# Matmuls by whole blocks, routing every 42 blocks, and gates from tile 100 on

## The chip, the cores and the metric

The kernel runs on one core of a Trainium2 chip. The metric is the device time of one launch in microseconds, the median of three runs.

## The reference

Two transformer blocks over 256 tokens of width 2048, in fp32. The change acts in the expert layer (PEER) of the first: every token is compared with two sets of keys, picks 16 of 16384 experts in each of 8 heads, and mixes them.

```python
q = (hf @ w_q).reshape(t, PEER_HEADS, 2, PEER_HALF)
s1 = jnp.einsum('thd,nd->thn', q[:, :, 0], sk[0]); s2 = ...
v1, i1 = lax.top_k(s1, 16); v2, i2 = lax.top_k(s2, 16)
...
experts = row * PEER_NKEYS + col
gates = jax.nn.softmax(cs, axis=-1)
a = jax.nn.gelu(jnp.einsum('chkd,cd->chk', expert_u[ec], hc))
w = (gc * a)
out = jnp.einsum('chk,chkd->cd', w, expert_v[ec])
```

## The kernel before

All weights are streamed from HBM in blocks of 128 x 1024 fp32 (512 KB). ScalarE copies each block rounded to fp32r (`hi`, two buffers), VectorE makes the rest (`lo = raw - hi`), and TensorE multiplies by both halves: a high pass has 512 columns (both halves of the tokens), a low pass 256. The experts are done densely: the first table (`w_u`, 128 tiles of two blocks) gives an activation of every expert for every token, kept in `GALL` for 192 tokens, and the second table (`w_v`, 256 blocks) is multiplied by activation times gate. Beside the query blocks (`w_qp`, 32 blocks) and the first table, VectorE does the top-16 routing, in slots of one block each, head pair by head pair; GpSimd scatters the gates of each head into a dense array in HBM (32 indirect DMAs a head), waits for all to land, and reads the array back in groups of four tiles. VectorE multiplies group n into `GALL` in `gate(n)`: the first `EARLY_GROUPS` groups one per tile during the last tiles of the first table, the others during the second table. The remaining 64 tokens are done in the second table by gathering their expert rows. Each engine takes its instructions in order, so a wait in `gate` also holds back the `lo` of the blocks behind it.

Of the kernel before, what the change touches and what calls it, by code (L numbers as in the profile page):

```python
# [20 lines left out]
P = 128  # L21
# [10 lines left out]
W = 512  # L32
# [20 lines left out]
FIRST = {}  # L53
# [14 lines left out]
TAIL_STEPS = H_PEER * TOPK // 2  # L68
TAIL_PARTS = 2 * TAIL_STEPS
TAIL_BATCH, TAIL_AHEAD = 8, 16  # L70
EARLY_GROUPS, EARLY_SLOTS = 20, 5
EARLY_TILE = N_EXPERT_TILES - EARLY_GROUPS
V_ORDER = [252, 254, 253, 255]
ROW_SLOTS = 3
# [3 lines left out]


ROUTE_TILES = 88  # L80
ROUTE_PAIR, ROUTE_NEXT, ROUTE_ASK = 33, 50, 27


def route_slot(g, step):
# [17 lines left out]
QP_BANKS = [(0, 1, 6, 7), (2, 3, 4, 5)]  # L102
# [34 lines left out]
def qp_tile(k):  # L137

    return 2 * HOME_QP[k // 2] + k % 2
# [20 lines left out]
def build(nc, a, out, x2_dram, gates_dram):  # L160
    with ExitStack() as ctx:
# [3 lines left out]
        def sem(name):  # L165
            return ctx.enter_context(nc.semaphore(name))
# [164 lines left out]
        bank = [ctx.enter_context(nc.psum_tensor(f"bank{b}", [P, 512], F32)) for b in range(8)]  # L331
# [9 lines left out]
        hi_ready = sem("hi_ready")  # L341
        lo_ready = sem("lo_ready")
        block_used = sem("block_used")
# [365 lines left out]
        def _(pe):  # L709
# [287 lines left out]
            def beside_qp(slot):  # L997

                if slot in (13, 21, 29, 37):
                    qp_scores(slot // 8 - 1)  # L1000
                if slot == 13:
                    pe.wait_ge(tm_ready, ready.next())
                    for t in range(2):
                        mm = pe.transpose(bank[7][:, t * P:t * P + P], REP[:, t], ident[:, :])
                    mm.then_inc(rstd_turned, 1)
# [4 lines left out]
            def high_by_tokens(acc, h_, s, k, first):  # L1010

                pe.matmul(acc[:, :], h_[:, s], xt[:, qp_tile(k)].rearrange("p w t -> p (w t)"), start=first, stop=False)  # L1012

            def low_by_tokens(acc, l_, s, k, last):

                return pe.matmul(acc[:, 0:T], l_[:, s], xt_hi[:, qp_tile(k)], start=False, stop=last)  # L1016

            for c in range(4):
                for q in range(8):
                    b = FIRST["w_qp"] + 8 * c + q  # L1020
                    if c == 0:
                        feed(q)
                        pe.wait_ge(turn_out, first_h2 + q + 1)
                        if q == 0:
                            pe.wait_ge(chunk_out, FIRST_CHUNK["w_qp"] - 1)
                    if c == 1 and q == 0:
                        pe.wait_ge(chunk_out, FIRST_CHUNK["w_qp"])
                        pe.wait_ge(turn_out, turns.n)
                    if c >= 2 and q == 0:
                        pe.wait_ge(qpt_out, 4 * (c - 1))  # L1030
                        pe.wait_ge(score_out, 2 * (c - 1))
                        pe.wait_ge(rstd_taken, 1)
                    h_, l_ = hi[b % 2], lo[b % 2]
                    for kk in range(2):
                        parts = [slice(kk * W + n * P, kk * W + n * P + P) for n in range(4)]
                        pe.wait_ge(hi_ready, 2 * b + kk + 1)
                        for n in range(4):
                            high_by_tokens(bank[QP_BANKS[c % 2][n]], h_, parts[n], 2 * q + kk, q == 0 and kk == 0)
                        pe.wait_ge(lo_ready, 2 * b + kk + 1)
                        for n in range(4):  # L1040
                            mm = low_by_tokens(bank[QP_BANKS[c % 2][n]], l_, parts[n], 2 * q + kk, q == 7 and kk == 1)
                        mm.then_inc(block_used, 1)
                    beside_qp(8 * c + q)

            def expert_u(j, i):
                g = FIRST_CHUNK["w_u"] + j
                if i is None and j < 2:
                    pe.wait_ge(qpt_out, 4 * 3)
                else:
                    pe.wait_ge(added, j - 1 if i is None else i * 4 + (j - 1))  # L1050
                for q in range(2):
                    b = FIRST["w_u"] + 2 * j + q
                    h_, l_ = hi[b % 2], lo[b % 2]
                    for half in range(2):
                        there = 2 * b + half + 1
                        tiles = range(4 * half, 4 * half + 4)
                        pe.wait_ge(hi_ready, there if i is None else i * 16 + there)
                        for kk in tiles:
                            high_by_tokens(bank[6 + g % 2], h_, slice(kk * P, kk * P + P), 8 * q + kk, 8 * q + kk == 0)
                        pe.wait_ge(lo_ready, there if i is None else i * 16 + there)  # L1060
                        for kk in tiles:
                            mm = low_by_tokens(bank[6 + g % 2], l_, slice(kk * P, kk * P + P), 8 * q + kk,
                                               8 * q + kk == 15)
                        mm.then_inc(block_used, 1)
                    if i is None:
                        beside_qp(32 + 2 * j + q)

            for j in range(ROUTE_TILES):
                expert_u(j, None)
# [33 lines left out]
            for k in range(4):  # L1103
                j, q = divmod(V_ORDER[k], 2)
# [615 lines left out]
        def _(dve):  # L1720
# [10 lines left out]
            def split(b, i=None, per=0, width=BLOCK, parts=2):  # L1731

                if i is None and b >= N_BLOCKS:
                    return
                s, d = RAW_SLOT[b], b % SPLIT_SLOTS
                for part in range(parts):
                    there = 2 * b + (2 // parts) * (part + 1)
                    dve.wait_ge(hi_ready, there if i is None else i * (2 * per) + there)
                    c = slice(part * width // parts, (part + 1) * width // parts)
                    dve.tensor_tensor(lo[d][:, c], raw[s][:, c], hi[d][:, c].bitcast(F32), ALU.subtract)\  # L1740
                       .then_inc(lo_ready, 2 // parts)
# [59 lines left out]
            def gain_pair(name, g, j):  # L1801

                n = turns.next()
                dve.wait_ge(turn_hi, n_hi.next())
                for e in range(2):
                    k = 2 * home(name, j) + e
                    ins = dve.scalar_tensor_tensor(out=xt_lo[:, k], in0=bank[4 + n % 2][:, e * T:e * T + T],  # L1807
                                                   scalar=gain[:, g + 2 * j + e:g + 2 * j + e + 1],
                                                   in1=xt_hi[:, k].bitcast(F32), op0=ALU.mult, op1=ALU.subtract)
                ins.then_inc(turn_out, 1)  # L1810
# [537 lines left out]
            def beside_route(slot):  # L2348

                while at_step[0] < 4 and route_slot(*at_step) <= slot:  # L2350
                    at_step[:] = next(route)

            for slot in range(32):
                split(FIRST["w_qp"] + 1 + slot)
                if slot in LATE["h2"]:
                    gain_pair("w_out", G_H2, LATE["h2"][slot])
                beside_qp(slot)
                beside_route(slot)

            def add_u(j, i=None):  # L2360

                acc = bank[6 + (FIRST_CHUNK["w_u"] + j) % 2]
                dst = u_low[j % 2]
                dve.wait_ge(low_out, j + 1 if i is None else i * 4 + (j + 1))
                dve.tensor_tensor(dst, acc[:, 0:T], dst, ALU.add).then_inc(u_sum, 1)
                dve.wait_ge(u_sum, j + 1 if i is None else i * 4 + (j + 1))
                dve.tensor_tensor(dst, dst, rstd_row[:, :], ALU.mult).then_inc(added, 1)

            dve.wait_ge(x2_saved, 16)
            for b in range(2 * ROUTE_TILES):  # L2370
                split(FIRST["w_u"] + 1 + b)
                if b and b % 2 == 0:
                    add_u(b // 2 - 1)
                beside_qp(32 + b)
                beside_route(32 + b)

            with dve.Fori(0, (EARLY_TILE - ROUTE_TILES) // 4) as i:
                for n in range(8):
                    split(FIRST["w_u"] + 1 + 2 * ROUTE_TILES + n, i, 8)
                    if n % 2 == 0:  # L2380
                        add_u(ROUTE_TILES - 1 + n // 2, i)
            for j in range(EARLY_TILE, N_EXPERT_TILES):
                split(FIRST["w_u"] + 1 + 2 * j)
                add_u(j - 1)
                split(FIRST["w_u"] + 2 + 2 * j)
                gate(j - EARLY_TILE)

            def low_weights(j):
# [45 lines left out]
            for j in range(N_EXPERT_TILES):  # L2434
                b = FIRST["w_v"] + 2 * j + 1
# [11 lines left out]
                n = j // GATE_GROUP + 1  # L2447
# [412 lines left out]
```

## Time and profile before

| | before |
|---|---|
| median of 3 runs | 2906.97 us (2904.36 to 2909.07) |
| the profiled execution | 2914.22 us, span 2912.4 us |
| TensorE busy | 2875.4 us (99%) |
| VectorE busy | 2185.7 us (75%) |
| ScalarE busy | 1601.7 us (55%) |
| GpSimd busy | 788.1 us (27%) |
| HBM traffic | 651.59 MB, mean 224 GB/s |

Busy times are those of the whole span; stages differ. Times inside the span are counted from its start. The query blocks and the first table lie at about 670 to 1484 us, the second table at about 1484 to 2093 us. TensorE's busy time covers pipelined matmuls, whose ends are modelled, so the number of matmuls in a window tells its pace.

### The profile page before, as it was taken

The numbers are of one execution on the slowest core, as the hardware profiler recorded it, in microseconds if no ns is written. First come the engines' busy times: TensorE is split into PE (matmuls) and PEld (weight loads), VectorE is DVE, ScalarE is ACT, GpSimd is POOL, SyncE is SP. The second block draws the span as 40 slices with busy tenths as digits, with TensorE's granted clock in tenths as the row PEclk, the third lists the DMA queues.
The fourth block names the chain that finished last, engine by engine and source line by source line (L and its number), as shares of the span: only waits on it lengthen the run. The fifth ranks groups of instructions, "written<-read, shape, count | busy, mean of one in ns | idle before, by whom it ended". The sixth has DMA issues, their size and how long they took to land.

```text
span 2912.4 us, 43586 instructions
## 1 busy us (share of the span) xinstructions
PE 2875.4 (99%) x14190; PEld 2418.6 (83%) x14190; DVE 2185.7 (75%) x3943; ACT 1601.7 (55%) x3209; POOL 788.1 (27%) x524
## 2 busy tenths in 40 slices
PE   8999999999999999999989999999999999999999
PEld 7888888888888888888878888877788888888887
DVE  5568778756888888866768888888867686578865
ACT  5445564555566565655545555555654345556654
POOL 0000000000067777776045556654100000000000
PEclk9999999999999999999999999999999999999999
DMA  7786555466577778788879999999766566653355
GB/s 250 256 258 223 165 168 165 160 189 206 180 194 195 195 194 193 190 197 236 263 233 342 368 356 376 360 376 333 250 199 192 159 183 186 194 182 122 116 167 180
DMA packets 216878, 651.59 MB, mean 224 GB/s; under 512 B 51568, under 2 KB 60528, under 8 KB 215632
## 3 DMA queue, kind: packets, MB, share of 16 engines
q1 hardware_dynamic: 150064, 539.89, 57.6%
q0 software_dynamic: 57136, 105.26, 12.8%
q10 hardware_dynamic: 9520, 4.50, 0.5%
q8 instruction: 80, 1.31, 0.2%
q14 instruction: 78, 0.64, 0.1%
HBM read 628.47 MB, written 21.07 MB: 223 GB/s over the span
## 4 chain that ended last, share of the span: by engine, by line
PE 91%; DVE 4%; DMA 2%; POOL 1%; issue 1%; ACT 0%; SPq 0%; DVEq 0%; ACTq 0%; POOLq 0%
PE bank L1012 18%; PE bank L749 14%; PE bank L753 14%; PE bank L750 14%; PE bank L1016 9%; PE bank L1092 3%; PE bank L1093 3%; PE bank L1087 3%; PE bank L1088 3%; PE bank L1089 3%; PE bank L720 1%; DMA hall<-in_w_v,hall 1%; DVE lo L1740 1%; PE bank L816 1%; POOL hall L575 1%
## 5 line engine op out<-in xcount | busy, mean ns | idle before, releaser
L1256 ACT ACTIVATE hi<-raw 128x512 fp32r<-128x512 f32 (+1 forms) x1810 | 1122.2, 631 | 1094.1 <-PE bank L753 601.5
L1740 DVE TENSOR_TENSOR lo<-raw,hi 128x512 fp32r<-128x512 f32 (+2 forms) x1671 | 1204.8, 735 | 539.1 <-ACT hi L1256 526.7
L749 PE MATMUL bank<-hi,xt 128*128 128x512 f32 (+1 forms) x1924 | 765.1, 398 | 0.6 <-DVE xt L1807 0.6
L750 PE MATMUL bank<-hi,xt 128*128 128x512 f32 (+1 forms) x1924 | 749.3, 390 | 0.0
L1012 PE MATMUL bank<-xt,hi 128*128 128x512 f32 x2304 | 629.2, 394 | 0.0
L753 PE MATMUL bank<-lo,xt 128*128 128x512 f32 (+1 forms) x1924 | 593.3, 390 | 1.3 <-DVE lo L1740 1.2
L559 POOL DMA_INDIRECT gates_scratch<-picked,place x256 | 418.4, 1635 | 269.4 <-DVE picked L2301 160.7
L1012 PEld LDWEIGHTS bank<-xt,hi 128*128 128x128 f32 x2304 | 393.8, 189 | 52.8
L753 PEld LDWEIGHTS bank<-lo,xt 128*128 128x128 f32 x1924 | 361.2, 188 | 79.8 <-DVE lo L1740 3.6
L749 PEld LDWEIGHTS bank<-hi,xt 128*128 128x128 f32 x1924 | 363.2, 189 | 71.3 <-DVE xt L1807 1.3
L750 PEld LDWEIGHTS bank<-hi,xt 128*128 128x128 f32 x1924 | 363.5, 189 | 69.9
L1016 PEld LDWEIGHTS bank<-xt,lo 128*128 128x128 f32 x2304 | 353.5, 189 | 49.1
L1016 PE MATMUL bank<-xt,lo 128*128 128x256 f32 x2304 | 366.5, 281 | 0.0
L570 POOL DMA_INDIRECT hall<-in_w_v,hall x128 | 213.9, 1671 | 258.2 <-DVE hall L2412 225.2
L1092 PE MATMUL bank<-lo,w_both 128*128 128x512 f32 x512 | 201.8, 394 | 14.9 <-DVE lo L1740 14.9
L1087 PE MATMUL bank<-hi,w_both 128*128 128x512 f32 x512 | 201.0, 393 | 1.3 <-issue 1.3
L1088 PE MATMUL bank<-hi,w_both 128*128 128x512 f32 x512 | 200.9, 392 | 0.0
L1093 PE MATMUL bank<-lo,w_both 128*128 128x512 f32 x512 | 200.9, 392 | 0.0
L1089 PE MATMUL bank<-hi,w_both 128*128 128x512 f32 x512 | 200.5, 392 | 0.0
L1256 ACT ACTIVATE hi<-hall 128x512 fp32r<-128x512 f32 x232 | 134.0, 624 | 111.6 <-PE bank L1093 111.5
L2412 DVE SCALAR_TENSOR_TENSOR hall<-hall 128x1024 f32<-128x1024 f32 x128 | 163.6, 1281 | 18.6 <-DMA hall<-in_w_v,hall 18.0
L1740 DVE TENSOR_TENSOR lo<-hall,hi 128x1024 fp32r<-128x1024 f32 x116 | 141.8, 1222 | 34.2 <-ACT hi L1256 34.1
(262 smaller groups left out, 2274.2 us busy)
## 6 DMA issues: line engine op xcount, KB each, us to landing
raw<-in_w_u SPq DMA_DIRECT2D x256, 512.0 KB
raw<-in_w_v SPq DMA_DIRECT2D x140, 512.0 KB
raw<-in_w_ein SPq DMA_DIRECT2D x128, 512.0 KB
hall<-in_w_v SPq DMA_DIRECT2D x116, 512.0 KB, 6.4
raw<-in_w_oin SPq DMA_DIRECT2D x72, 512.0 KB
raw<-in_w_att SPq DMA_DIRECT2D x64, 512.0 KB
raw<-in_w_gate SPq DMA_DIRECT2D x64, 512.0 KB
raw<-in_w_out SPq DMA_DIRECT2D x32, 512.0 KB
```

The lines of the kernel that those rows point to most:

```text
L559: gp.indirect_dma_start(cells, bass.IndirectOffsetOnAxis(ap=place[0:n, c:c + 1], axis=0), picked[0:n, c:c + 1], None, compute_op=ALU.add). ...
L749: pe.matmul(acc[t], xh[t], h_[:, s], start=first, stop=False)
L750: pe.matmul(acc[t], xl[t], h_[:, s], start=False, stop=False)
L753: mm = pe.matmul(acc[t], xh[t], l_[:, s], start=False, stop=last)
L1012: pe.matmul(acc[:, :], h_[:, s], xt[:, qp_tile(k)].rearrange("p w t -> p (w t)"), start=first, stop=False)
L1016: return pe.matmul(acc[:, 0:T], l_[:, s], xt_hi[:, qp_tile(k)], start=False, stop=last)
L1087: pe.matmul(acc[n][0], w_first[0], h_[:, s[n]], start=first, stop=False)
L1088: pe.matmul(acc[n][0], w_first[1], h_[:, s[n]], start=False, stop=False)
L1092: pe.matmul(acc[n][0], w_first[0], l_[:, s[n]], start=False, stop=last)
L1093: pe.matmul(acc[n][1], w_rest, l_[:, s[n]], start=False, stop=last).then_inc(block_used, 1)
L1256: act.activation(hi[d][:, c], raw[s][:, c], ACT.Copy).then_inc(hi_ready, 2 // parts)
L1740: dve.tensor_tensor(lo[d][:, c], raw[s][:, c], hi[d][:, c].bitcast(F32), ALU.subtract)\
```

## The change

Three things change. In the query blocks and the first table TensorE does all high passes of a block and then all low passes, and waits for `lo` once per block; VectorE makes `lo` there in one instruction of 1024 columns and not in two of 512. A head pair is routed every 42 blocks and not every 50. And 28 groups of gates (112 tiles) and not 20 are multiplied in during the first table, from tile 100 on and not from 108; four groups and not twelve are left to the second.

```diff
-EARLY_GROUPS, EARLY_SLOTS = 20, 5
+EARLY_GROUPS, EARLY_SLOTS = 28, 5
 EARLY_TILE = N_EXPERT_TILES - EARLY_GROUPS
...
-ROUTE_PAIR, ROUTE_NEXT, ROUTE_ASK = 33, 50, 27
+ROUTE_PAIR, ROUTE_NEXT, ROUTE_ASK = 33, 42, 27
...
 (expert_u, TensorE; the query blocks likewise)
-                    for half in range(2):
-                        there = 2 * b + half + 1
-                        tiles = range(4 * half, 4 * half + 4)
-                        pe.wait_ge(hi_ready, there if i is None else i * 16 + there)
-                        for kk in tiles:
-                            high_by_tokens(bank[6 + g % 2], h_, slice(kk * P, kk * P + P), 8 * q + kk, 8 * q + kk == 0)
-                        pe.wait_ge(lo_ready, there if i is None else i * 16 + there)
-                        for kk in tiles:
-                            mm = low_by_tokens(...)
-                        mm.then_inc(block_used, 1)
+                    there = 2 * b if i is None else i * 16 + 2 * b
+                    for kk in range(8):
+                        if kk % 4 == 0:
+                            pe.wait_ge(hi_ready, there + kk // 4 + 1)
+                        high_by_tokens(bank[6 + g % 2], h_, slice(kk * P, kk * P + P), 8 * q + kk, 8 * q + kk == 0)
+                    pe.wait_ge(lo_ready, there + 2)
+                    for kk in range(8):
+                        mm = low_by_tokens(...)
+                        if kk % 4 == 3:
+                            mm.then_inc(block_used, 1)
...
 (VectorE, query blocks and first table)
-                split(FIRST["w_qp"] + 1 + slot)
+                split(FIRST["w_qp"] + 1 + slot, parts=1)
...
-                split(FIRST["w_u"] + 1 + b)
+                split(FIRST["w_u"] + 1 + b, parts=1)
...
             for j in range(EARLY_TILE, N_EXPERT_TILES):
-                split(FIRST["w_u"] + 1 + 2 * j)
+                split(FIRST["w_u"] + 1 + 2 * j, parts=1)
                 add_u(j - 1)
-                split(FIRST["w_u"] + 2 + 2 * j)
+                split(FIRST["w_u"] + 2 + 2 * j, parts=1)
                 gate(j - EARLY_TILE)
```

The scatters, the readback and the multiplication themselves are not changed:

```python
            # GpSimd
            for h in range(H):
                if h:
                    gp.wait_ge(scattered, 16 * 2 * TOPK * h)
                gp.wait_ge(routed, h // 2 + 1)
                for t in range(2):
                    n = P if t == 0 else DENSE - P
                    for k in range(TOPK):
                        gp.indirect_dma_start(cells, ..., picked[0:n, c:c + 1], None, compute_op=ALU.add).then_inc(scattered, 16)
...
            gp.wait_ge(scattered, 16 * 2 * TOPK * H)
            for n in range(EARLY_GROUPS):
                take_gates(n)
...
            # VectorE
            def gate(n):
                dve.wait_ge(gates_in[gate_slot(n)], 16 * gate_round(n))
                dve.wait_ge(chunk_out, FIRST_CHUNK["w_u"] + GATE_GROUP * (n + 1))
                g = GALL[:, GATE_GROUP * n:GATE_GROUP * n + GATE_GROUP]
                dve.tensor_tensor(g, g, GATE_IN[gate_slot(n)], ALU.mult).then_inc(gated, 1)
```

## Rows read from the trace of the kernel before

**Rows 1.** Windows: busy us (instructions) of PE, PEld, DVE, ACT, POOL; clock; DMA share; GB/s.

```profile
1300.00:1400.00 100.00, 100.00 (x571) 87.36 (x570) 65.29 (x113) 57.99 (x126) 52.44 (x40) 1.00 0.84 234
...
1900.00:2000.00 100.00, 94.55 (x402) 76.63 (x401) 82.84 (x89) 54.90 (x123) 48.69 (x29) 0.97 0.96 361
```

**Rows 2.** What writes or reads the gates' array: ns min/median/max, first and last start us.

```profile
L559 POOL DMA_INDIRECT gates_scratch<-picked,place x256: 1407/1562/2065, 814.6 to 1353.8; - x128
...
L588 POOL DMA_DIRECT2D hall<-gates_scratch x20: 537/537/623, 1358.9 to 1452.3; - x20
...
  DVE picked L2301: 160.7, 3
  issue: 114.8, 312
...
  DMA gates_scratch<-picked,place: 13.1, 4
```

**Rows 3.** The gates' multiplication (line 1955): same columns.

```profile
L1955 DVE TENSOR_TENSOR hall<-hall x20: 951/953/954, 1372.5 to 1479.1; 128x768 f32<-128x768 f32 x20
```

More of the change, by code:

```diff
@@ L1033, in _ @@
                     h_, l_ = hi[b % 2], lo[b % 2]
+                    parts = [[slice(kk * W + n * P, kk * W + n * P + P) for n in range(4)] for kk in range(2)]
                     for kk in range(2):
-                        parts = [slice(kk * W + n * P, kk * W + n * P + P) for n in range(4)]
                         pe.wait_ge(hi_ready, 2 * b + kk + 1)
                         for n in range(4):
-                            high_by_tokens(bank[QP_BANKS[c % 2][n]], h_, parts[n], 2 * q + kk, q == 0 and kk == 0)
-                        pe.wait_ge(lo_ready, 2 * b + kk + 1)
+                            high_by_tokens(bank[QP_BANKS[c % 2][n]], h_, parts[kk][n], 2 * q + kk, q == 0 and kk == 0)
+                    pe.wait_ge(lo_ready, 2 * b + 2)
+                    for kk in range(2):
                         for n in range(4):
-                            mm = low_by_tokens(bank[QP_BANKS[c % 2][n]], l_, parts[n], 2 * q + kk, q == 7 and kk == 1)
+                            mm = low_by_tokens(bank[QP_BANKS[c % 2][n]], l_, parts[kk][n], 2 * q + kk, q == 7 and kk == 1)
                         mm.then_inc(block_used, 1)
@@ L1053, in expert_u @@
                     h_, l_ = hi[b % 2], lo[b % 2]
-                    for half in range(2):
-                        there = 2 * b + half + 1
-                        tiles = range(4 * half, 4 * half + 4)
-                        pe.wait_ge(hi_ready, there if i is None else i * 16 + there)
-                        for kk in tiles:
-                            high_by_tokens(bank[6 + g % 2], h_, slice(kk * P, kk * P + P), 8 * q + kk, 8 * q + kk == 0)
-                        pe.wait_ge(lo_ready, there if i is None else i * 16 + there)
-                        for kk in tiles:
-                            mm = low_by_tokens(bank[6 + g % 2], l_, slice(kk * P, kk * P + P), 8 * q + kk,
-                                               8 * q + kk == 15)
-                        mm.then_inc(block_used, 1)
+                    there = 2 * b if i is None else i * 16 + 2 * b
[5 more added lines that the diff above has]
+                    for kk in range(8):
+                        mm = low_by_tokens(bank[6 + g % 2], l_, slice(kk * P, kk * P + P), 8 * q + kk, 8 * q + kk == 15)
+                        if kk % 4 == 3:
+                            mm.then_inc(block_used, 1)
                     if i is None:
@@ L2378, in _ @@
                 for n in range(8):
-                    split(FIRST["w_u"] + 1 + 2 * ROUTE_TILES + n, i, 8)
+                    split(FIRST["w_u"] + 1 + 2 * ROUTE_TILES + n, i, 8, parts=1)
                     if n % 2 == 0:
```

## Prediction

> Where the change acts, TensorE bounds the kernel: it is busy 100% of the window, 571 matmuls in 100 us, so one block of 16 matmuls takes 2.80 us and one tile of the first table 5.6 us [rows 1]. VectorE has room, so fewer and longer subtractions free time that nobody waits for; the same matmuls in another order I count as no change.
>
> The decisive part is when the gates come. The first gate transfer leaves GpSimd only when all 256 scatters have landed [rows 2]. They run from 814.6 to 1353.8 us: 539 us, of which 256 x 1.635 = 418 us are the scatters themselves, about 94 us gaps of issue, 13.1 us four waits for landings, and only about 15 us waits for the routing (the rest of the 160.7 us lies before the first scatter). Routing every 42 blocks hands over a pair each 118 us, but a pair of 64 scatters needs 130 us: GpSimd becomes the limit, and its end moves up by only 5 to 15 us, to about 1347 us; three more head borders now wait for landings, 3.3 us each. With 3.5 us for the last landing and 5 to 7 us for the transfer, the first gates are there at about 1356 us.
>
> VectorE now asks for them at tile 100 and not at 108: 8 x 5.6 = 45 us before 1372.5, at 1328 us [rows 3]. It stands about 28 us, makes no low halves meanwhile, and TensorE, some 4 us behind, stands about 24 us; the clock, 0.97 in a window with 5.5 us idle [rows 1], adds about 3 us. A faster order of passes would not help, since 28 tiles still follow that landing.
>
> In return eight gates of 0.95 us and their transfers leave the second table, where TensorE idles 5.5 us in the window shown at a DMA share of 0.96; I give back 7 us. Sum: 2907 + 24 + 3 - 7 = 2927 us.
>
> The strongest way to the other side: the scatters run some 5% faster beside the longer VectorE instructions, the stall vanishes, and the relieved second table yields 10 us: 2897 us.
>
> I predict 2927 us, 2911 to 2940; faster 0.08, within 0.2% 0.06, slower 0.86.

## The result and the profile after

| | before | after |
|---|---|---|
| median | 2908.02 us (6 runs) | 2972.26 us (6 runs, 2967.8 to 2977.24) |
| the profiled execution | 2914.22 us, span 2912.4 | 2972.03 us, span 2970.2 |
| ratio | | 1.0222, 95% interval 1.0207 to 1.0236 |

The kernel became 64 us slower; 20 us had been forecast (2927 against 2907). With `lo` made in one instruction the scatters of the gates took longer, the first gates came 43 us later than foreseen, and VectorE and TensorE stood for them. The profiled execution of before lay 6 us above its median, so the two spans differ by only 57.8 us.

The windows of the kernel after (busy us and instructions of PE, PEld, DVE, ACT, POOL; clock; DMA share; GB/s):

```profile
1200.00:1300.00 100.00, 100.00 (x574) 87.97 (x573) 57.66 (x71) 53.53 (x127) 84.99 (x42) 1.00 0.76 196
1300.00:1400.00 100.00, 30.20 (x172) 26.17 (x170) 15.94 (x21) 16.36 (x37) 78.86 (x56) 0.67 0.39 73
...
1900.00:2000.00 100.00, 97.55 (x423) 80.09 (x422) 82.00 (x87) 56.85 (x126) 56.57 (x38) 0.98 0.99 371
```

The second line answers to the first of [rows 1]: TensorE made 172 matmuls where it had made 571. It is one hole, and what follows it is the wait for the first gates. TensorE's two longest waits in the kernel after (us in total, times, longest; L1016 is a low pass of the first table, L1092 one of the second):

```profile
PE bank L1016 <- DVE lo L1740: 70.7, 1, 70.7
PE bank L1092 <- DVE lo L1740: 8.7, 3, 4.6
```

The multiplication of the gates (ns min/median/max, first and last start), and what VectorE waited for there:

```profile
L1955 DVE TENSOR_TENSOR hall<-hall x28: 950/951/957, 1398.8 to 1549.3; 128x768 f32<-128x768 f32 x28
...
  DMA hall<-gates_scratch: 74.0, 1
```

What writes or reads the gates' array, in the same columns as [rows 2]:

```profile
L559 POOL DMA_INDIRECT gates_scratch<-picked,place x256: 1407/1616/2600, 813.2 to 1389.8; - x128
...
L588 POOL DMA_DIRECT2D hall<-gates_scratch x28: 537/537/742, 1393.4 to 1522.3; - x28
...
  DVE picked L2301: 146.3, 1
...
  DMA gates_scratch<-picked,place: 18.4, 7
```

VectorE finished its last `lo` at 1324.8 us and then stood 74.0 us; in [rows 3] the first multiplication, at 1372.5, came without a wait. The last scatter did not begin a little earlier than in [rows 2] but 36 us later (1389.8 against 1353.8), although the scatters no longer waited for the routing at all: the 146.3 us are one wait, the one before the first scatter. Two lines of the page name the scatters in the kernel after, one of the chain that ended last and one of the costliest groups (busy us, mean ns | idle before, releaser):

```profile
POOL gates_scratch L559 16%; PE bank L749 7%; PE bank L753 7%; PE bank L750 7%; PE bank L1092 3%; PE bank L1093 3%; PE bank L1087 3%; PE bank L1089 3%; PE bank L1088 3%; PE bank L1012 3%; PE bank L1016 2%; DMA hall<-in_w_v,hall 1%; DVE lo L1740 1%; DMA gates_scratch<-picked,place 1%; POOL hall L575 1%
...
L559 POOL DMA_INDIRECT gates_scratch<-picked,place x256 | 475.8, 1859 | 248.5 <-DVE picked L2301 146.3
```

The scatters are 16% of the chain that ended last. One takes 1859 ns in the mean, where it took 1.635 us before, and all of them together 475.8 us and not 418. The timeline shows how, in the kernel after (start us, us, engine line op; GpSimd and VectorE, others left out):

```profile
1211.91 1.22 DVE L1740 TENSOR_TENSOR lo<-raw,hi 128x1024 fp32r<-128x1024 f32 x1 [0.77 <-ACT hi L1256]
...
1212.07 2.49 POOL L559 DMA_INDIRECT gates_scratch<-picked,place  x1 [0.30 <-issue]
...
1214.71 1.23 DVE L1740 TENSOR_TENSOR lo<-raw,hi 128x1024 fp32r<-128x1024 f32 x1 [1.57 <-ACT hi L1256]
...
1214.86 2.49 POOL L559 DMA_INDIRECT gates_scratch<-picked,place  x1 [0.30 <-issue]
...
1318.00 1.23 DVE L1740 TENSOR_TENSOR lo<-raw,hi 128x1024 fp32r<-128x1024 f32 x1 [0.72 <-issue]
...
1318.88 1.64 POOL L559 DMA_INDIRECT gates_scratch<-picked,place  x1 [0.30 <-issue]
...
1342.09 1.56 POOL L559 DMA_INDIRECT gates_scratch<-picked,place  x1 [0.31 <-issue]
...
1374.31 1.41 POOL L559 DMA_INDIRECT gates_scratch<-picked,place  x1 [0.30 <-issue]
```

The last two fall in the time in which VectorE stands: 1.56 us for a scatter of 128 rows (each head has 16 of these and then 16 of 64 rows) and 1.41 us for one of 64. The 128-row scatter of 1212.07 takes 2.49 us. The subtraction under way when it began had 1.06 us to run (1211.91 + 1.22 = 1213.13), and the scatter is 0.93 us late. The 64-row one of 1318.88 takes 1.64 us, 0.23 more than its 1.41, and its subtraction had 0.35 us to run. In both cases the scatter is late by what was left of the subtraction, less 0.13 us. And 2.49 plus the gap of 0.30 is 2.79 us, just the time of a block: every scatter of that stretch (1184 to 1226 us) begins some 0.15 us behind a subtraction, so each one pays.

Undisturbed, the 256 scatters would take 378 us (128 of 1.55 us and 128 of 1.41). They took 418 us before and 476 after, so the kernel before already lost 40 us to its subtractions of 512 columns, and the changed one lost 97.

### The profile page after: what moved, and what is told of

The parts are those of the page before. It is cut to its first block, busy times and chain, and to the rows that moved or that the text cites. A ratio compares the mean times of both kernels' runs of the same rounds, so it can differ in the third digit from the quotient of the medians.

```text
span 2970.2 us, 43398 instructions
## 1 busy us (share of the span) xinstructions
PE 2869.1 (97%) x14190; PEld 2418.7 (81%) x14190; DVE 2152.5 (72%) x3655; ACT 1572.0 (53%) x3209; POOL 836.1 (28%) x524
## 4 chain that ended last, share of the span: by engine, by line
PE 47%; POOL 17%; issue 4%; DVE 3%; DMA 2%; ACT 0%; DVEq 0%; POOLq 0%; ACTq 0%
POOL gates_scratch L559 16%; PE bank L749 7%; PE bank L753 7%; PE bank L750 7%; PE bank L1092 3%; PE bank L1093 3%; PE bank L1087 3%; PE bank L1089 3%; PE bank L1088 3%; PE bank L1012 3%; PE bank L1016 2%; DMA hall<-in_w_v,hall 1%; DVE lo L1740 1%; DMA gates_scratch<-picked,place 1%; POOL hall L575 1%
## 5 line engine op out<-in xcount | busy, mean ns | idle before, releaser
L1256 ACT ACTIVATE hi<-raw 128x512 fp32r<-128x512 f32 (+1 forms) x1810 | 1091.6, 628 | 1103.5 <-PE bank L753 596.7
L1740 DVE TENSOR_TENSOR lo<-raw,hi 128x512 fp32r<-128x512 f32 (+2 forms) x1383 | 1165.5, 856 | 570.4 <-ACT hi L1256 538.8
L1012 PE MATMUL bank<-xt,hi 128*128 128x512 f32 x2304 | 579.0, 393 | 0.0
L559 POOL DMA_INDIRECT gates_scratch<-picked,place x256 | 475.8, 1859 | 248.5 <-DVE picked L2301 146.3
L1012 PEld LDWEIGHTS bank<-xt,hi 128*128 128x128 f32 x2304 | 415.4, 189 | 74.5
L749 PEld LDWEIGHTS bank<-hi,xt 128*128 128x128 f32 x1924 | 362.7, 189 | 70.7 <-DVE xt L1807 0.8
L1016 PEld LDWEIGHTS bank<-xt,lo 128*128 128x128 f32 x2304 | 314.8, 191 | 94.3 <-DVE lo L1740 72.1
L1016 PE MATMUL bank<-xt,lo 128*128 128x256 f32 x2304 | 322.5, 283 | 70.7 <-DVE lo L1740 70.7
L570 POOL DMA_INDIRECT hall<-in_w_v,hall x128 | 206.3, 1612 | 262.6 <-DVE hall L2412 230.9
L1092 PE MATMUL bank<-lo,w_both 128*128 128x512 f32 x512 | 201.0, 393 | 8.7 <-DVE lo L1740 8.7
```

The source lines that it names most:

```text
L559: gp.indirect_dma_start(cells, bass.IndirectOffsetOnAxis(ap=place[0:n, c:c + 1], axis=0), picked[0:n, c:c + 1], None, compute_op=ALU.add). ...
L749: pe.matmul(acc[t], xh[t], h_[:, s], start=first, stop=False)
L1092: pe.matmul(acc[n][0], w_first[0], l_[:, s[n]], start=False, stop=last)
L1256: act.activation(hi[d][:, c], raw[s][:, c], ACT.Copy).then_inc(hi_ready, 2 // parts)
```

## The experiments

Theory A: a scatter is held back by the VectorE instruction in progress, so instructions of 1024 columns hold it back longer. Rival B: routing every 42 blocks leaves the scatters no rest and they slow each other. Rival C: the order of the passes does it. The rival that the place of the first gates alone makes the loss is put with the run that moves it back. Two parts of the change, the long `lo` and the first gates at tile 100, were undone one by one and together; the long `lo` was also put alone into the kernel before.

### Lo in halves again

```diff
-                split(FIRST["w_u"] + 1 + b, parts=1)
+                split(FIRST["w_u"] + 1 + b)
```

and so in the other four calls of query blocks and first table.

> This is the changed kernel with one thing undone: VectorE makes lo in the query blocks and the first table in two instructions of 512 columns again; the order of passes, routing every 42 blocks and gates from tile 100 stay. Theory A: a scatter waits for the VectorE instruction in progress, so 1024 columns (1.22 us) hold it back longer than 512 (0.69 us). Then the scatters' mean falls from 1.859 us back to about 1.64 us, the last one starts at about 1345 and not at 1390, VectorE waits about 27 us for the first gates and not 74, and the time is about 2925 us (2918 to 2932). Rival B: the scatters slow each other, because routing every 42 blocks leaves them no rest. Rival C: the order of passes does it. By B or C the mean stays at 1.86 us, the wait near 74 us and the time near 2970 us.

Measured: 2906.06 us (10 runs), ratio to before 0.999 (0.998 to 0.9999). The time is within 0.2% of the kernel before, although the denser routing and the new order of passes are still in, so neither B nor C makes the loss. The scatters of this run, and how long VectorE waited for the first gates:

```profile
L559 POOL DMA_INDIRECT gates_scratch<-picked,place x256: 1407/1548/2050, 811.9 to 1319.7; - x128
...
  DVE hall L1955: 9.0, 1
```

Both sizes were missed to the good side: the mean is 1.580 us (404.4 us in all, as the page has it), the last scatter starts at 1319.7, VectorE waits 9.0 us and TensorE 5.3. The timeline of this run shows why halves cost less (`x2` stands for two subtractions of 512 columns, 0.69 us each, that overlap by 0.08 us in the trace):

```profile
1212.46 1.29 DVE L1740 TENSOR_TENSOR lo<-raw,hi 128x512 fp32r<-128x512 f32 x2 [1.50 <-ACT hi L1256]
...
1213.01 1.57 POOL L559 DMA_INDIRECT gates_scratch<-picked,place  x1 [0.30 <-issue]
...
1234.81 1.29 DVE L1740 TENSOR_TENSOR lo<-raw,hi 128x512 fp32r<-128x512 f32 x2 [1.50 <-ACT hi L1256]
1234.93 1.85 POOL L559 DMA_INDIRECT gates_scratch<-picked,place  x1 [0.30 <-issue]
```

Halves hold a scatter back too, again by what is left of the one under way, less 0.13 us. The 64-row one of 1234.93 began with 0.57 us left of the first half and takes 1.85 us, 0.44 more than its 1.41. It did not wait for the second half as well: that would have been another 0.6 us. The 128-row one of 1213.01 began 0.14 us before the first half ended and was late by 0.02 us at most. So it is not VectorE's busy stretch that counts but the length of one instruction: at the boundary between two the scatter gets through. Some miss the boundary and wait for the second half; the longest scatter of this run took 2.05 us, the longest of the changed kernel 2.60. Over all 256 the delay sums to 26 us here, against 97.

### Long lo alone, in the kernel before

```diff
-                split(FIRST["w_u"] + 1 + b)
+                split(FIRST["w_u"] + 1 + b, parts=1)
```

> This is the kernel before with one thing changed: VectorE makes lo in the query blocks and the first table in one instruction of 1024 columns; old order of passes, routing every 50 blocks, gates from tile 108. Theory A: the scatters' mean rises to about 1.86 us, the first gates come at about 1408 us, where VectorE asks at 1372: a wait of about 36 us and a time of about 2943 us (2935 to 2952), though nothing of the routing or the gates was moved. Rivals B and C: mean 1.64 us, no wait at the first gate, 2905 to 2910 us.

Measured: 2939.36 us (4 runs), ratio 1.0117 (1.0099 to 1.0135). Theory A holds: the time, the mean and the wait lie by what it gave. With old routing, old order and old place of the gates:

```profile
L559 POOL DMA_INDIRECT gates_scratch<-picked,place x256: 1407/1680/2602, 811.8 to 1396.1; - x128
...
  DVE hall L1955: 34.5, 1
```

The mean is 1.894 us; VectorE waits 34.5 us and TensorE stands once in the first table, for 32.1 us.

### First gates at tile 108 again

```diff
-EARLY_GROUPS, EARLY_SLOTS = 28, 5
+EARLY_GROUPS, EARLY_SLOTS = 20, 5
```

> This is the changed kernel with one thing undone: 20 groups early again, so VectorE asks for the first gates at tile 108. By theory A the scatters still run long (mean about 1.86 us or a little more, since the standing VectorE no longer hastens the last of them so early), the gates come at about 1410 us, asked for at about 1369: a wait of about 41 us, a time of about 2945 us (2938 to 2953). If the place of the first gate alone made the loss, there would be no wait and about 2908 us.

Measured: 2945.84 us (4 runs), ratio 1.0132 (1.0111 to 1.0154). The later place takes back 26 us of the 64 and leaves 38: VectorE still waits, so the place of the first gates alone is not the cause.

```profile
L559 POOL DMA_INDIRECT gates_scratch<-picked,place x256: 1407/1680/2600, 811.7 to 1401.0; - x128
...
  DVE hall L1955: 41.9, 1
```

### Both undone

> This is the changed kernel with both undone: lo in halves and the first gates at tile 108; the order of passes and routing every 42 blocks stay. By theory A the gates are there at about 1352 us, asked for at about 1369: no wait, and about 2905 us (2900 to 2910), the gain of the tighter pace of eight and eight passes (574 against 571 matmuls in 100 us). By rival B or C a wait of 30 us or more stays and the time is above 2935 us.

Measured: 2901.89 us (10 runs), ratio 0.9983 (0.9974 to 0.9993). No wait at the first gate, nothing of the loss left; what remains of the change, the order of the passes and the denser routing, is 6 us faster than before. Over the query blocks and the first table this run took 811.7 us from the first high pass to the last (661.7 to 1473.4), the kernel before 815.7 (664.1 to 1479.8). The line of this run, then that of the kernel before:

```profile
L1012 PE MATMUL bank<-xt,hi x2304: 387/393/481, 661.7 to 1473.4; 128*128 128x512 f32 x192
...
L1012 PE MATMUL bank<-xt,hi x2304: 387/396/481, 664.1 to 1479.8; 128*128 128x512 f32 x192
```

The four kernels with the new order of passes and routing every 42 blocks, as medians, against 2908.1 us before (19 runs):

| | lo in halves | lo in one |
|---|---|---|
| first gates at tile 108 | 2901.9 | 2945.8 |
| first gates at tile 100 | 2906.1 | 2972.3 |

## Why the prediction was wrong

The main cause of the measured outcome is the longer VectorE instruction. With `lo` made in one subtraction of 1024 columns the GpSimd scatters took 1.86 us each and not 1.635, the last began at 1389.8 us, and VectorE, which needs their result at 1325 us, stood 74.0 us; TensorE stood 70.7 us behind it. With `lo` back in halves and all else as changed, the kernel took 2906.1 us against 2972.3; with the long `lo` put alone into the kernel before, 2939.4 against 2908.1. The long `lo` costs 66 us where the first gates are asked for at tile 100 and 44 us at tile 108 (2945.8 against 2901.9).

**The step that failed: "fewer and longer subtractions free time that nobody waits for".** The forecast counted them as VectorE's own time only. The time of the 256 scatters was carried over unchanged as 418 us; it measured 475.8. The forecast's counter-case had them run 5% faster beside the longer instructions; they took 14% longer. A scatter that begins while a subtraction runs waits for its end: 2.49 us for one of 128 rows, which takes 1.56 with VectorE standing. The delay is what was left of the subtraction less 0.13 us: this holds within 0.03 us for 110 of 111 scatters of the kernel before and 126 of 127 of the changed one, counting those that began at least 0.045 us into a subtraction and 0.15 us before its end. Those that began earlier than that into one came first and were not late. Subtractions of 512 columns do the same, by 0.5 us at most where those of 1024 reach 1.05, and between two of them back to back a waiting scatter gets in. Joining two halves removes that boundary. Against scatters that nothing disturbs (378 us in all, 128 of 1.55 us and 128 of 64 rows of 1.41) the kernel before lost 40 us, the changed one 97, and the changed one with halves 26.

**Which VectorE instructions do it.** By the Trainium skill (SBUF — State Buffer, section Who interferes with whom) a VectorE instruction with two SBUF inputs contends with a GpSimd instruction that reads SBUF, through shared ports that it calls an exclusive lock. The traces agree: the subtraction reads `raw` and `hi`, both in SBUF, and a 64-row scatter that began 0.35 us before its end was 0.23 us late. The kernel before holds the comparison with other instructions of 0.4 us (start us, us, engine line op):

```profile
842.49 0.43 DVE L2367 TENSOR_TENSOR u_low<-u_low,rstd_row 128x256 f32<-128x256 f32 x1
842.58 1.75 POOL L559 DMA_INDIRECT gates_scratch<-picked,place  x1 [0.30 <-issue]
...
1016.04 0.42 DVE L2365 TENSOR_TENSOR u_low<-bank,u_low 128x256 f32<-128x256 f32 x1
1016.20 1.56 POOL L559 DMA_INDIRECT gates_scratch<-picked,place  x1 [3.50 <-DMA gates_scratch<-picked,place]
...
1187.59 0.41 DVE L2212 MAX8 hall<-hall 128x8 f32<-128x256 f32 x1
1187.71 1.55 POOL L559 DMA_INDIRECT gates_scratch<-picked,place  x1 [0.30 <-issue]
```

The first has both inputs in SBUF and the scatter is 0.2 us late. The second reads one of its inputs from `bank`, in PSUM, the third has one input: 0.26 and 0.29 us were left of them, and the scatters took 1.56 and 1.55 us, their time undisturbed. In all six traces 22 scatters began with 0.19 to 0.37 us left of the PSUM form, and none was late by more than 0.02 us.

The same section of the Trainium skill infers that such a two-input instruction does not stall GpSimd's making of descriptors. For a plain transfer that GpSimd issues this case agrees; the scatters were held all the same. In the changed kernel one read of the gates began 0.19 us into a long subtraction and took 0.54 us, as with VectorE elsewhere:

```profile
1403.77 1.23 DVE L1740 TENSOR_TENSOR lo<-raw,hi 128x1024 fp32r<-128x1024 f32 x1
...
1403.96 0.54 POOL L588 DMA_DIRECT2D hall<-gates_scratch  x1 [3.39 <-DVE hall L1955]
```

What sets the scatter apart is that it takes its rows from indices in `picked`, in SBUF. That reading these is what waits is argued from this difference and not shown.

**The mechanism of the wait was right, its size was not.** The forecast had the first gates at 1356 us, VectorE asking at 1328, and TensorE standing 24 us. VectorE did ask at 1325, but the gates came at 1398.8. Against the kernel before, the scatters' own time rose by 57.4 us and the waits for landings by 5.3, while the waits for the routing after the first scatter fell by some 14 us and the gaps of issue by 11.8 (95.6 to 83.8); with a start 1.4 us earlier this is, within 1 us, the 36 us by which the last scatter began later (1389.8 against 1353.8), where the forecast had it 7 us earlier. That TensorE follows a few us behind VectorE held (74.0 and 70.7), and so did the path from the last scatter to the gates, 9 us (1389.8 to 1398.8).

**The end of the scatters with halves was set too late.** The forecast had routing every 42 blocks move it up by only 5 to 15 us. With `lo` in halves and all else as changed it moved by 34 us, from 1353.8 to 1319.7. The waits for the routing after the first scatter fell from 14 to 0.3 us, the gaps of issue from 95.6 to 84.2, and the scatters' sum from 418 to 404, while the waits for landings rose from 13.1 to 20.4; the start was 2.7 us earlier. The order of passes differs there too, and no run parts it from the routing. So asking at tile 100 would have cost little: 4 us (2906.1 against 2901.9). Beside long subtractions the denser routing gained nothing: with the long `lo` put alone into the kernel before, still routed every 50 blocks, the scatters never waited for the routing after the first one and the last began at 1396.1 us, against 1401.0 with routing every 42 blocks and the new order. There, asking at tile 100 cost 26 us (2972.3 against 2945.8). It was not the whole 45 us by which VectorE asks earlier: the scatters run undisturbed while it stands, and the gates came 11 us sooner (1398.8 against 1409.9).

**Order of passes: right that it decides nothing, wrong that it is nothing.** Eight high passes and then eight low ones save about 4 us over 288 blocks: 811.7 us against 815.7 from the first high pass to the last, with `lo` in halves and the gates at tile 108. Between 1300 and 1400 us, where neither kernel routes any more, that run made 575 matmuls and the kernel before 571, both at a granted clock of 1.00, so it is not the routing. Why the order matters was not tried.

**Clock.** 3 us had been put down for the clock after the stop; the first 8 low passes behind it took 2.07 us where later ones took 1.12, the first 8 high ones 3.57 where later ones took 2.00, so 2.5 us, and then full pace. The granted clock of 1325 to 1400 us, nearly all of it the stop, was 0.56, near the lower of the two levels, 1.2 GHz of 2.4.

**Second table.** 7 us were to come back from it. From its first low pass to its last, the three kernels with 20 early groups and other parts of the change took 596.6 to 597.4 us and the kernel before 602.6; with 28 groups it was 592.9 us in the changed kernel and 595.4 with halves. So 1 to 5 us come from the gates moved out. The other 5 us or so lie between the profile of before and runs that do the same in that stretch, and are not the change's.

The profiles then add up. Over the query blocks and the first table: 70.7 + 2.5 - 4 = 69.2 us, measured 69.5 (663.2 to 1548.4 against 664.1 to 1479.8). Less 9.7 us in the second table and 2.0 in all the rest, this is the 57.8 us between the spans.

What stays open: whether a one-input instruction of 1024 columns would let the scatters pass as the ones of 0.4 us do, and which part of a scatter it is that waits. No kernel was built for either.

## What to carry to other kernels

The length of one VectorE instruction can matter to another engine even where VectorE has time to spare: before two instructions with two SBUF inputs are joined, look for GpSimd work beside them, above all DMAs that GpSimd issues by index, and count its time again. A chain of many small steps on a side engine has no slack once something waits for its last one, so its end time is to be recomputed by each part of a change that touches it, and a deadline moved nearer should be tried apart from parts that can slow the chain.

## What the runs showed of the hardware that had not been expected

- An indirect DMA of GpSimd (128 rows) took 1.56 us with VectorE standing and 2.49 when it began 0.15 us into a subtraction of 1024 columns (1.22 us). Beside subtractions of 512 columns it took 2.05 us at most.
- The delay is what is left of the VectorE instruction, less 0.13 us (1.06 left, 0.93 late; 0.35 left, 0.23 late). It shows only behind instructions with both inputs in SBUF; a plain DMA of GpSimd beside the same subtraction took its usual 0.54 us.
- The scatters can fall into step with the blocks: 2.49 us plus a gap of 0.30 is the 2.79 us of a block, so for some 40 us each scatter began 0.15 us behind a subtraction and paid nearly the full price (42 scatters in 100 us, where the run with halves made 51).
- Grouping 8 matmuls of 512 columns and then 8 of 256, in place of 4 and 4 twice, came with a pace of 3174 matmuls and not 3160 in the 553 us from 767 to 1320, at a granted clock of 1.00 in both.
